# A decoder layer on eight cores: dilated chunks in another order, stores and loads issued at other steps, offsets inside the constants

### Which function is being tuned?

```python
def _qkv(x, g, w):                      # w: (1024, 6 * 512)
    proj = _rmsnorm(x, g) @ w
    return q_sb, k_sb, v_sb, q_dil, k_dil, v_dil      # 8 heads of 64 each
...
def _sb_attend(q, k, v, mask, sb_bias):               # stick-breaking
    z = einsum('bqhd,bkhd->bhqk', q, k) * d ** -0.5 + sb_bias[None, :, None, None]
    log_1m = where(mask, log_sigmoid(-z), 0.0)
    excl = cumsum(log_1m, axis=3, reverse=True) - log_1m
    a = where(mask, exp(log_sigmoid(z) + excl), 0.0)
    return einsum('bhqk,bkhd->bqhd', a, v)
...
# dilated: softmax over windows (128,1), (512,4), (2048,16) with a relative bias
def _finish(x, o_a, o_b, g_sb, g_dil, w_out, g_mlp, w_up, w_down):
    mixed = concatenate([_rmsnorm(flat(o_a), g_sb), _rmsnorm(flat(o_b), g_dil)]) @ w_out
    x = x + mixed
    hdn = relu(_rmsnorm(x, g_mlp) @ w_up)
    return x + square(hdn) @ w_down
```

### What does the change do?

The steps get new numbers; the dilated chunks run as three key chunks, values, key, values; new sample values are made for one pair at a time; the store of new values stands at the second value chunk; the residual's load moves from the dense block to the `dsum` step; the bias of a pair is fetched at another step; the first tile of a value chunk does its high products first; and the offsets come as columns of the block of constants.

```diff
 CONST_COLUMNS = [..., ("neg_other", 1),
-                 ("lanes", 3)]
+                 ("lanes", 3), ("offsets", HEADS), ("offsets_s", 2)]
...
-PROMPT_AT = [(9, 24), (18, 28), (30, 48), (40, 52), (54, 72), (64, 76), (78, 96), (86, 96)]
-
-WEIGHTS = [("k", 0, 0), ("k", 1, 1), ("v", 1, 2), ("v", 0, 0), ("k", 2, 1), ("k", 3, 0), ("v", 3, 2), ("v", 2, 1)]
+PROMPT_AT = [(9, 24), (18, 28), (34, 49), (42, 53), (55, 78), (65, 80), (75, 96), (85, 96)]
+
+WEIGHTS = {
+    SB: [("k", 0, 2), ("k", 1, 0), ("v", 0, 1), ("v", 1, 2), ("k", 2, 0), ("k", 3, 2), ("v", 3, 1), ("v", 2, 0)],
+    DIL: [("k", 0, 2), ("k", 1, 1), ("k", 2, 0), ("v", 1, 2), ("v", 0, 1), ("k", 3, 0), ("v", 3, 2), ("v", 2, 1)]}
+CHUNKS = {SB: [("k", 0), ("k", 1), ("v", 0), ("k", 2), ("k", 3), ("v", 1)],
+          DIL: [("k", 0), ("k", 1), ("k", 2), ("v", 0), ("k", 3), ("v", 1)]}
+NEW_VALUES_AT = {(SB, 0): 8, (SB, 1): 10, (SB, 3): 28, (SB, 2): 33, (DIL, 1): 59, (DIL, 0): 64, (DIL, 3): 80, (DIL, 2): 82}
...
-        for k in (SB, DIL):
-            for g in range(2):
-                put(48 * k + (8, 32)[g], "vnew", k, g)
+        for (k, j), m in NEW_VALUES_AT.items():
+            put(m, "vnew", k, j)
...
-            put(48 + 8 * n, "sv", n)
+            put((50, 57, 66, 73)[n], "sv", n)
             for x in range(QUARTERS):
-                put(50 + 8 * n + 2 * x, "so", n, x)
+                put(51 + 8 * n + 2 * x, "so", n, x)
...
-        put(93, "squares", SB)
-        put(94, "norm", SB)
+        put(90, "squares", SB)
+        put(91, "norm", SB)
...
-            def load_offsets():
-
-                sp.dma_start(t["zb"][:, 0, :], bass.AP(a["sb_bias"].tensor, a["sb_bias"].offset, [[0, P], [1, HEADS]]))\
-                    .then_inc(offsets_in, 16)
-                for f in range(2):
-                    sp.dma_start(t["zb_s"][:, 0, f:f + 1], bass.AP(a["sb_bias"].tensor, a["sb_bias"].offset + 4 * f,
-                                                                   [[1, 4], [0, 32], [1, 1]])).then_inc(offsets_in, 16)
...
-                if s[0] == "natural":
-                    k = s[1]
-                    wait_copied(sp, ("vnew", k, 1))
+                if s[0] == "chunk" and chunks[s[1]][0] == "v" and chunks[s[1]][2] == 1:
+                    k = chunks[s[1]][1]
+                    wait_copied(sp, ("vnew", k, 2))
                     sp.dma_start(cx.v_out[k, OWN:OT, :], u["v_new"][new_rows(k), :]).then_inc(vnew_stored, 16)
...
-                if s[0] == "turn" and s[1] >= PAIRS - 1 and s[2:] == (0, 0) and s[1] + 1 < 2 * PAIRS:
+                if s == ("weigh", PAIRS - 1, 1):
+                    load_bias(0)
+                if s[0] == "exp" and s[2] == 0 and s[1] + 1 < 2 * PAIRS:
                     load_bias(s[1] + 1 - PAIRS)
...
+                if s[0] == "dsum":
+
+                    wait_out(sp, plan.last_item("k", DIL, PAIRS - 1))
+                    sp.wait_ge(s_logged, DU + 1)
+                    sp.dma_start(d["x"][:, :, :], a["x_own"]).then_inc(cx.resid_in, 16)
                 if s[0] == "ahead":
...
             def make_masks():
-                pool.wait_ge(offsets_in, 48)
                 pool.wait_ge(small_in, 32)
...
             def value_slot(c, s):
                 what, k, g = chunks[c]
                 if s == 0:
+                    pe.wait_ge(hi_done, max(load_number[x] for x in chunk_loads(c)) + 1)
+                elif s == 1:
                     wait_low(pe, c)
...
                     tile, kc, part = n // (3 * KC), n % (3 * KC) // 3, n % 3
+                    if tile == 0:
+                        kc, part = (n // 2, n % 2) if s == 0 else (n - 2 * KC, 2)
...
-            def new_values(k, g):
+            def new_values(k, j):
...
                 for kc in range(KC):
-                    for n in range(4):
-                        w = w_raw[:, load_slot["v", k, 2 * g + n // 2], 0, :].rearrange("p (k n) -> p k n", k=KC)
-                        last = pe.matmul(m_ps[n * 32:n * 32 + TS, 0:HD], u["x_new"][:, kc, :], w[:, kc, n % 2 * HD:(n % 2 + 1) * HD],
+                    for h in range(2):
+                        last = pe.matmul(m_ps[h * 32:h * 32 + TS, 0:HD], u["x_new"][:, kc, :], w[:, kc, h * HD:(h + 1) * HD],
                                          start=(kc == 0), stop=(kc == KC - 1))
...
         @block.scalar
         def _(act):
-            act.dma_start(d["x"][:, :, :], a["x_own"]).then_inc(cx.resid_in, 16)
```

More of the change, by code:

```diff
@@ L79, in __init__ @@
         q = [("q", k, j) for k in (SB, DIL) for j in range(PAIRS)]
-        kv = [(c, k, j) for k in (SB, DIL) for c, j in (("k", 0), ("k", 1), ("v", 0), ("k", 2), ("k", 3), ("v", 1))]
+        kv = [(c, k, j) for k in (SB, DIL) for c, j in CHUNKS[k]]
         self.chunks = q + kv
@@ L135, in __init__ @@
         put(90, "dv", 1)
-        for n, m in ((0, 91), (1, 92), (2, 94)):
+        for n, m in ((0, (91, 91)), (1, (92, 93)), (2, (95, 95))):
             for x in range(2):
-                put(m, "do", n, x)
-        put(93, "dv", 2)
-        put(94, "so_new", DIL)
+                put(m[x], "do", n, x)
+        put(90, "squares", SB)
+        put(91, "norm", SB)
+        put(92, "dv", 2)
+        put(93, "so_new", DIL)
         put(95, "so_add", DIL)
         put(95, "own", DIL)
-        put(93, "squares", SB)
-        put(94, "norm", SB)
         for step in (("ahead",), ("out", 0, 0), ("out", 0, 1), ("natural", DIL), ("value", 2 * PAIRS - 2), ("value", 2 * PAIRS - 1),
@@ L261, in attention_stage @@
     x_loaded = [sem(f"x_loaded{s}") for s in range(NX)]
-    gain_in, small_in, table_in, offsets_in = sem("gain_in"), sem("small_in"), sem("table_in"), sem("offsets_in")
+    gain_in, small_in, table_in = sem("gain_in"), sem("small_in"), sem("table_in")
     x_high, x_split, squared, paired = sem("x_high"), sem("x_split"), sem("squared"), sem("paired")
@@ L275, in picks @@
         return numbered[len(pick_banks):] if turn else numbered[:len(pick_banks)]
-    loads_of = [(what, k, j, slot) for k in (SB, DIL) for what, j, slot in WEIGHTS]
+    loads_of = [(what, k, j, slot) for k in (SB, DIL) for what, j, slot in WEIGHTS[k]]
     load_number = {(what, k, j): n for n, (what, k, j, _) in enumerate(loads_of)}
@@ L295, in attention_stage @@
     raw_loads_at, splits_at, lows_at = {}, {}, {}
[L296 to L320, removed]
+    k0, k1, v0, k2, k3, v1 = (plan.chunk_of[what, SB, j] for what, j in CHUNKS[SB])
+    raw_loads_at.update({k0: [1, 2], k1: [3], v0: [4], k2: [5, 6], k3: [7], v1: [8]})
+    splits_at.update({(k0, 1): [1], (k0, 2): [2], (k1, 0): [3], (v0, 2): [4], (k2, 0): [5], (k2, 1): [6], (k3, 0): [7], (v1, 2): [8]})
+    lows_at.update({("item", k0, 1): [1], ("vnew", SB, 0): [2], ("vnew", SB, 1): [3], ("item", v0, 2): [4], ("item", k2, 0): [5],
+                    ("vnew", SB, 3): [6], ("vnew", SB, 2): [7], ("item", v1, 2): [8]})
+    k0, k1, k2, v0, k3, v1 = (plan.chunk_of[what, DIL, j] for what, j in CHUNKS[DIL])
+    raw_loads_at.update({k0: [9, 10], k1: [11], k2: [12], v0: [13], k3: [14, 15]})
+    splits_at.update({(k0, 1): [9], (k0, 2): [10], (k1, 1): [11], (k2, 1): [12], (v0, 2): [13], (k3, 0): [14], (k3, 1): [15]})
+    lows_at.update({("item", k0, 1): [9], ("item", k0, 2): [10], ("vnew", DIL, 1): [11], ("vnew", DIL, 0): [12], ("item", v0, 2): [13],
+                    ("vnew", DIL, 3): [14], ("vnew", DIL, 2): [15]})
     root_parts = [(OWN0, T), (0, BANK), (BANK, 2 * BANK), (2 * BANK, OWN0)]
@@ L498, in _ @@
                     load_x(c - 1)
-                if c == 1:
-                    load_offsets()
             for g in range(KEYS_AT - 2, 3 * GROUPS):
@@ L506, in _ @@
                     c = s[1]
-                    if s in raw_loads_at:
+                    if c in raw_loads_at:
                         sp.wait_ge(acc_done, plan.first_item[c])
-                        for n in raw_loads_at[s]:
+                        for n in raw_loads_at[c]:
                             load_weights(n)
@@ L561, in low @@
                 if what == "v":
-                    wait_made(pool, ("vnew", k, j // 2))
+                    wait_made(pool, ("vnew", k, j))
                 pool.tensor_tensor(out=w_parts[:, slot, 0, :], in0=w_raw[:, slot, 0, :], in1=w_parts[:, slot, 1, :].bitcast(F32),
@@ L593, in make_masks @@
                 pool.tensor_copy(t["identb"][:, :], t["ident"])
-                for z in ("zb", "zb_s"):
-                    last = pool.tensor_scalar(t[z][:, 1, :], t[z][:, 0, :], -1.0, None, ALU.mult)
+                for z in ("offsets", "offsets_s"):
+                    last = pool.tensor_scalar(t[f"neg_{z}"][:, :], t[z], -1.0, None, ALU.mult)
                 last.then_inc(masks_made, 1)
@@ L628, in _ @@
                         .then_inc(pad_in, 16)
-                if s[0] == "turn" and s[1] >= PAIRS - 1 and s[2:] == (1, 1) and s[1] + 1 < 2 * PAIRS:
+                if s[0] == "turn" and s[1] >= PAIRS - 1 and s[2:] == (0, 1) and s[1] + 1 < 2 * PAIRS:
                     pad_bias(s[1] + 1)
@@ L701, in value_slot @@
```

(56 more changed lines are left out.)

### What does the profiler show before the change?

How to read it: one execution, slowest core, us unless ns; L and a number is a source line. 1 busy time by engine, 2 the same in 40 slices (tenths; PEclk the granted TensorE clock), 3 DMA queues, 4 the chain that set the end, 5 groups by cost and what they waited for, 6 DMA issues and landing times. The chain is left out here.

```text
span 537.7 us, 11897 instructions; the slowest of 8 cores (522.3 to 537.7 us)
## 1 busy us (share of the span) xinstructions
PE 460.1 (86%) x4570; PEld 422.0 (78%) x4570; DVE 192.8 (36%) x369; ACT 137.9 (26%) x296; POOL 107.3 (20%) x84
## 2 busy tenths in 40 slices
PE   2369679999998797999999997987059999999995
PEld 2369658788877787979899795877059999999995
DVE  2378784846438525142130262412000322100002
ACT  2155233454333152214332032341022000000001
POOL 2035534141305122324525032000000000000000
PEclk9869897999999898999999999898559999999998
DMA  6584964464572634665574623219966888886001
GB/s 154 160 264 116 285 195 132 144 177 134 176 218 77 162 121 128 196 200 136 147 196 167 162 77 127 62 34 313 338 240 243 295 273 294 282 275 229 1 0 43
DMA packets 29165, 93.73 MB, mean 174 GB/s; under 512 B 7032, under 2 KB 13944, under 8 KB 24200
## 3 DMA queue, kind: packets, MB, share of 16 engines
q1 hardware_dynamic: 23192, 74.36, 44.6%
q0 software_dynamic: 4800, 17.53, 11.1%
q10 hardware_dynamic: 1120, 1.09, 0.7%
HBM read 91.39 MB, written 10.16 MB: 189 GB/s over the span
## 5 line engine op out<-in xcount | busy, mean ns | idle before, releaser
L698 PE MATMUL both_acc<-pr_w_parts,pr_x_parts 128*128 128x256 f32 x768 | 105.5, 292 | 2.9 <-DVE at_KT L1301 2.9
L680 PE MATMUL both_acc<-pr_x_parts,pr_w_parts 128*128 128x344 f32 x576 | 103.5, 333 | 3.6 <-DVE at_KT L1301 3.0
L698 PEld LDWEIGHTS both_acc<-pr_w_parts,pr_x_parts 128*128 128x128 f32 x768 | 97.5, 195 | 8.7 <-issue 7.7
L680 PEld LDWEIGHTS both_acc<-pr_x_parts,pr_w_parts 128*128 128x128 f32 x576 | 93.3, 193 | 9.6 <-issue 8.1
L563 POOL TENSOR_TENSOR pr_w_parts<-ra_w_raw,pr_w_parts 128x1024 fp32r<-128x1024 f32 x15 | 37.7, 2523 | 49.2 <-PE at_misc L713 40.7
L1036 ACT ACTIVATE at_wT<-at_turned 128x512 f32<-128x512 f32 x32 | 19.2, 599 | 53.1 <-PE at_turned L745 52.2
L671 PE MATMUL both_acc<-at_kT,qu_w_query 128*128 128x136 f32 x128 | 21.1, 339 | 12.3 <-DMA qu_w_query<-in_w_in 8.4
L671 PEld LDWEIGHTS both_acc<-at_kT,qu_w_query 128*128 128x128 f32 x128 | 20.8, 248 | 12.9 <-issue 12.7
L989 ACT ACTIVATE pr_w_parts<-ra_w_raw 128x1024 fp32r<-128x1024 f32 x16 | 16.9, 1057 | 54.0 <-DMA ra_w_raw<-in_w_in 54.0
L1679 ACT ACTIVATE de_square<-de_x 128x136 f32<-128x136 f32 x8 | 2.1, 308 | 108.9 <-DVE de_x L1691 108.9
L1651 PE MATMUL de_third<-de_h,de_w 128*128 128x136 f32 x256 | 30.0, 279 | 0.0
(11 more groups left out here) (188 smaller groups left out, 634.8 us busy)
## 6 DMA issues: line engine op xcount, KB each, us to landing
de_w<-in_w_rest SPq DMA_DIRECT2D x36, 1024.0 KB, 5.9
ra_w_raw<-in_w_in SPq DMA_DIRECT2D x16, 512.0 KB, 6.5
qu_w_query<-in_w_in SPq DMA_DIRECT2D x8, 512.0 KB, 10.7
at_stay<-by_distance SPq DMA_DIRECT2D x8, 512.0 KB
out<-in_win_k SPq DMA_DIRECT2D x8, 510.0 KB
out<-in_win_v SPq DMA_DIRECT2D x8, 510.0 KB
fi_x<-in_xT SPq DMA_DIRECT2D x8, 344.0 KB, 9.4
at_ring<-in_win_k SPq DMA_DIRECT2D x4, 512.0 KB, 4.3
```

The source lines that it names most:

```text
L680: last = pe.matmul(acc[:, i % 2, 0:BANK], w[:, kc, :], x[:, kc, cols], start=(kc == 0 and part == 0), stop=(kc == KC - 1 and part == 2))
L698: last = pe.matmul(acc[:, i % 2, 0:2 * P], x[:, kc, tile * P:(tile + 1) * P], w[:, :, kc, :], start=(kc == 0 and part == 0), stop=(kc == K ...
```

### What were the times without the change?

| | before |
|---|---|
| time, median of 3 | 536.69 us (536.64 to 536.97) |
| profiled execution, time | 539.22 us |
| its span, slowest core | 537.7 us |
| TensorE matmul busy | 460.1 us (86%) |
| VectorE / ScalarE / GpSimd busy | 192.8 / 137.9 / 107.3 us |
| moved by DMA | 93.73 MB, mean 174 GB/s |

### What was expected?

The prediction took the gap between attention and dense block, not TensorE, as the bound where the change acts most. It summed 536.7 - 18.7 (gap) - 3 (front) - 2 (reordered chunks) = 513.0 us, range 506.5 to 519.5, 8 times in 10.

### Did it help?

Faster: a run takes 5.7% less time than it did.

| | before | after |
|---|---|---|
| time, median | 536.66 us (536.18 to 536.97, 4 runs) | 505.86 us (505.17 to 507.30, 4 runs) |
| ratio | | 0.943, 95% interval 0.9408 to 0.9452 |
| profiled execution, time / span | 539.22 / 537.7 us | 505.97 / 504.4 us |
| span, mean over the 8 cores | 530.2 us | 498.9 us |

The change makes the kernel 30.8 us (5.7%) faster; the forecast was 513.0 us, with a range from 506.5 to 519.5.

A forecast was written before the change was run, and what follows sets the result against it.

The forecast's parts named there:

- the seam: Between attention and dense block: moving the store ahead of the weight loads lets TensorE resume near 376.5, 18.7 us gained.
- the reordering: Dilated chunks before the gap between the blocks: their new order touches waits of a few us, counted as 2 us gained.
- The weights keep up: Start of the dense block: weights come at 333 GB/s against 283 GB/s drawn, so nothing is given back.
- The residual's load: Taken out of the dense block and issued earlier on the SyncE queue; no gain of its own in the sum.
- The front: Kernel start: three offset loads leave the SyncE queue; of TensorE's 8.4 us wait for query weights, 3 us counted.
- The strongest way to slower: Dilated stage: earlier residual load and bias fetches delay other loads, new order starves TensorE; about 540 us, slower chance 0.03.

### Why the prediction missed, narrowly: the seam was right, the reordering was mis-sized

The forecast was 513.0 us (506.5 to 519.5); measured were 505.86, a gain of 30.8 us instead of 23.7. The direction and the main cause were right, the sum was 7 us short. Below, the mean core span is the mean over cores of the time from a core's first to its last instruction; of it the whole change gained 28.6 us in the runs set side by side here.

**The main cause: a 16 KB store stood behind 10 MB of weight loads (right, 18.7 us).** The attention block could not end before the SyncE queue had seen the store of the dilated new values land, and that store was issued after ten 1 MB loads. TensorE sat idle 21.3 us between its last attention matmul and its first dense one, the seam. The prediction put the new end of the seam where VectorE's last work ends and got 18.7 us; in the mean of eight cores the idle fell from 21.3 to 2.55 us, 18.7 less. With the store alone put back behind the loads the idle was 22.4 us again and the mean core span grew by 21.3 us; with the store alone moved on the kernel before, the time fell 14.8 us (549.25 to 534.46, both in one group of runs) and the idle to 2.51 us on every core. In the slowest core's trace before, the ten loads were issued from 361.08 us and the store at 367.97; VectorE was done at 375.83, and TensorE went on at 395.24. At the 333 GB/s of the gap the ten loads, 10.5 MB, take 31.5 us, so by this estimate they had landed at about 392.6. The Trainium skill, on its page "DMA: Bandwidth & Descriptors", section "Queues, rings and completion order", has each DMA engine take descriptors in the order of the ring, and the semaphore's increment land only after that engine's earlier writes. By that a short store issued last waits for what was issued before it on the same engines, and the trace agrees.

**The weights keep up (right).** The prediction set 333 GB/s in the gap against 283 GB/s drawn by TensorE in full flow. After the change the loads ran at 331 GB/s from 363 to 380 us while TensorE was busy 16.93 of 17 us, and the dense block took 141.1 us against 141.8.

**The residual's load (put at nothing).** The prediction named it only as a danger in the queue. It was a small help: with it left at the start of the dense block it landed 10.0 to 11.6 us after its issue, beside the weight loads, where it took 3.8 to 5.1 in the kernel before; the dense block was 2.9 us and the mean core span 5.0 us longer. With the seam closed its late place costs nothing: the reordering alone, with the residual still loaded in the dense block and the store behind the weights, had a dense block of 141.9 us.

**The front: 3 us predicted, 3.9 measured (mean of eight cores; near as a sum, its parts larger).** Three loads of offsets stood in the SyncE queue ahead of the third query load. The first key matmul moved from 42.7 to 38.8 us, and TensorE's wait for query weights fell from 3.3 to 0.1 us in the mean; the prediction read 8.4 us on the worst core and cut them to 3 because x groups bound the stage as well. That this came near the mean of the cores was luck in part. Put back into the changed kernel, where no engine waited for them at the front, the three loads moved the first key matmul to 44.7 us and the mean core span by 6.0; with GpSimd waiting for them it was 45.7 us and 3.3. So the cost lies in the queue, not in GpSimd's wait, and the loads alone are worth more than the 3.9: with the old order kept, taking them away moved the first key matmul from 42.7 to 38.2 us, and with the new order and the loads kept it came at 44.9. On the core whose profile was read before, it stood at 48.3 us, the latest of eight, and against the slowest core after that would have given 9.6 us.

**The reordering: 2 us predicted, 8.0 measured. This is the step that failed.** The prediction wrote the new order of dilated chunks and steps off as touching waits of a few us, and gave no row for the 2 us. In the stretch from the first key matmul to the last attention matmul TensorE was idle 26.8 us before and 18.5 after, with the busy time the same (297.6 and 297.9 us). The dilated half of that stretch gave 5.5 us, and 2.9 more came from the SB half, where the step numbers changed too and which the prediction did not count. No single wait is long. In the mean of the eight cores the scores no longer wait 4.5 us for VectorE, nor the first output projection 1.9, the transposes 1.6 and the window values 1.1; the waits for the copy-out of keys fell from 4.9 to 3.0 us; 3.7 us of other waits came. TensorE is busy over 90% of that stretch, so an idle us there moves all that follows.

Kernels with the old order and with the new one stand apart in this idle time: 24.8 to 29.3 us in the four traced with the old order, 17.7 to 19.9 in the seven with the new, whatever else was changed in them. With the old order put back into the changed kernel the mean core span was 8.6 us longer. The reordering alone on the kernel before shortened the stretch by 9.3 us, of which 3.9 were left in the mean core span; part of the rest was lost to a later front (46.1 us instead of 43.1 on the six cores compared) and a longer seam (22.3 instead of 21.5).

The parts do not add: undone one by one they cost 21.3 (store), 3.3 to 6.0 (offsets), 5.0 (residual) and 8.6 us (order), 38 to 41 together, where all of them gave 28.6 by the same measure. A part of that is the measure, which leaves out some slower cores of the kernel before: over all eight cores of the two profiles the difference is 31.3 us. Another part is that the residual's move is worth nothing while the seam is closed.

**The strongest way to slower (wrong, as it was rated).** The early residual load and bias fetches did not starve TensorE: after the change its longest wait between the first key matmul and the last attention matmul on core 4 is 4.1 us, for VectorE's logits.

### What carries over to other kernels?

Where a block ends with a wait for its stores, look at what was issued ahead of the last store on the same queue: a store of 16 KB behind ten 1 MB loads held this block's end until they were in, 21.3 us of TensorE's time, and moving the store cured it. Whoever opens such a gap should look at once for the loads that used to land in it. For a reordering, add up all small waits of the bottleneck engine over the stretch before calling the term small. The sum bounds the gain and does not give it: 26.8 us stood there, and 8.3 went. Take each stretch from every core, since the front alone differed by 8.6 us between the cores of one run.

### What did the runs show of the hardware that was not expected?

Three loads that move 5 KB in 384 short runs (32 B and 4 B each) took 4.98 us to issue on the SyncE queue of the kernel before. The second query load behind them then needed 6.90 us to issue, against 0.88 for the same load in the changed kernel; the first behind them needed 0.79, against 3.34. GpSimd, which waited for their data, went on at 25.6 us, about 17 us after the last was issued. Put back into the changed kernel with no engine waiting for them, they delayed the first key matmul by 5.9 us in the mean of eight cores. The Trainium skill, page "DMA: Bandwidth & Descriptors", section "Why a DMA increments its semaphore by 16 and not by 1", says that one descriptor moves one contiguous run of the last dimension. The trace agrees: the packets under 512 B fell from 7,032 to 6,624 with these loads gone, by 408, and were 7,032 again with them put back, so their 384 runs went one by one. The change cured it by putting the same numbers as columns of a block that is loaded anyway.

A load of 544 KB on ScalarE's queue took 3.8 to 5.1 us to land with the weight loads through, and 10.0 to 11.6 us beside 1 MB loads from the SyncE queue: a queue of its own did not shield it from them.
